# Reading layer 0's first conditioning in four pieces, and running seven panels in four passes over K

## What was changed

The shift and scale of the first norm are read in four pieces, each of 512 shift and 512 scale columns, 16 units a piece. Only the first piece comes before the first panel. The seven panels that ran in two passes of eight K chunks run in four passes of four chunks; DVE adds passes b, c and the last to the eviction of pass a. The panel `glr` moves between the second and third qk panel of the last pass. The order of the input turns is changed so that the chunks of one column group are complete together, they begin at unit 4, and the parameter turns come after the last unit. The sum of the squares before the first mean square is no longer made on GpSimd (which left four matmuls on ones): PE accumulates 16 matmuls on ones. The later conditioning pieces start five items further on. `XIN` lies elsewhere.

```diff
--- before.py
+++ after.py
@@ -37,7 +37,9 @@
 
 ADA_COLS = 1024
 SUPERS = 6 * D // ADA_COLS
-FIRST = (0, 2)
+FIRST = (0,)
+QUARTERS = 4
+PASSES = ("a", "b", "c", "")
 
 C_N1, C_N2, C_BADA = 0, 16, 32
 C_GN, C_CW, C_CB, C_BA, C_BX, C_LAM, C_RN, C_FG, C_AL = 128, 134, 158, 164, 170, 176, 182, 186, 202
@@ -91,11 +93,8 @@
     def out(part, q, k0, nk):
         return Panel(part, l, q, "w_out", l * D + 128 * k0, nk, k0, "M", 256 * q)
 
-    def low_half(p):
-        return Panel(p.kind + "a", l, p.i, p.mat, p.row, KC // 2, 0, p.act, p.col, p.width, p.widths)
-
-    def high_half(p):
-        return Panel(p.kind, l, p.i, p.mat, p.row + D // 2, KC // 2, KC // 2, p.act, p.col, p.width, p.widths)
+    def quarter(p, q):
+        return Panel(p.kind + PASSES[q], l, p.i, p.mat, p.row + D // 4 * q, KC // 4, KC // 4 * q, p.act, p.col, p.width, p.widths)
 
     mix = [w_in("qk", i, 192 * i, 192, ((0, DK), (DK, DK))) for i in range(4)]
     mix += [w_in("glr", 0, 1536, RANK, ((0, 128),))]
@@ -104,7 +103,7 @@
         mix += blocks(block, col, n)
     if l == 0:
         split = mix[0:4] + mix[5:8]
-        mix = [low_half(p) for p in split] + [high_half(p) if p in split else p for p in mix]
+        mix = [quarter(p, q) for q in range(3) for p in split] + [quarter(p, 3) if p in split else p for p in mix[0:2] + mix[4:5] + mix[2:4] + mix[5:]]
     for part, k0, nk in (("outG", 0, 4), ("outL", 4, 8), ("outR", 12, 4)):
         mix += [out(part, q, k0, nk) for q in range(8)]
     ffn, first = [], 0
@@ -131,9 +130,9 @@
 
             supers = []
             if (l, half) == (0, 0):
-                supers = [((0, 1), -1, (8, 2, 2, 2, 2)), ((0, 3), 5, (3, 3, 3, 3, 2, 2))]
-                supers += [((0, 4), 14, (0, 2) * 7 + (2,)), ((0, 5), 30, (0, 2) * 7 + (2,))]
-                supers += [((0, 6 + j), 46 + 13 * j, (0, 2, 2) * 4) for j in range(6)]
+                supers = [((0, 1), -1, (5, 3, 3, 3, 2)), ((0, 2), 5, (2, 2, 3, 3, 3, 3)), ((0, 3), 12, (2, 2, 3, 3, 3, 3))]
+                supers += [((0, 4), 19, (0, 2) * 7 + (2,)), ((0, 5), 35, (0, 2) * 7 + (2,))]
+                supers += [((0, 6 + j), 51 + 13 * j, (0, 2, 2) * 4) for j in range(6)]
             elif half == 1 and l + 1 < DEPTH:
                 supers = [((l + 1, s), 21 * s, (0, 2, 0, 2, 0, 2, 0, 2, 0, 0) * 2) for s in range(SUPERS)]
             beside = {}
@@ -201,7 +200,7 @@
 def job_table():
 
     par = [f"par{i}" for i in range(7)]
-    order = [(0, "c")] + [(0, f"x{t}_{k}") for t in range(3) for k in range(4)] + [(0, n) for n in par] + [(0, "ss1")]
+    order = [(0, "c")] + [(0, f"x{t}_{k}") for k in range(4) for t in range(3)] + [(0, n) for n in par] + [(0, "ss1")]
     order += [(0, f"first{s}") for s in FIRST]
     for l in range(DEPTH):
         order += [(l, n) for n in mixer_jobs()] + [(l, f"hist{j}") for j in range(3)] + [(l, "ss2")]
@@ -222,7 +221,7 @@
                                                         ("rkvs", "_0"), ("rqk", ""))]
     table = {}
     for l in range(DEPTH):
-        at = panels["z", l, 8].end
+        at = panels["z", l, 8].end if l else panels["qk", l, 3].end
         for name in mixer_jobs():
             if name == "lev0_0":
                 at = panels["z", l, 12].end
@@ -293,7 +292,7 @@
         BLK = T * 4
         n_at = m_at - 2 * KC * BLK
         l_at = m_at - KC * BLK
-        XIN = at("XIN", [P, 3, D], f32, n_at)
+        XIN = at("XIN", [P, 3, D], f32, m_at + 4096)
         SROWS = at("SROWS", [P, len(FIRST), 256], f32, m_at)
         CIN = at("CIN", [9, D], f32, z_at + 34 * BLK)
         SQ = at("SQ", [P, KC, T], f32, l_at)
@@ -494,9 +493,12 @@
                     else:
                         sp.wait_ge(split_ready, freed_at)
                 if kind == "A":
-                    row, col = a * D + P * (b % KC), ADA_COLS * (b // KC)
-                    sp.dma_start(RAW[:, i % 4].rearrange("p c n -> p (c n)"),
-                                 w_ada[row:row + P, col:col + ADA_COLS]).then_inc(raw_loaded[i % 4], 16)
+                    row, s = a * D + P * (b % KC), b // KC
+                    if s < QUARTERS:
+                        src = w_ada[row:row + P, 0:2 * D].rearrange("p (h q n) -> p h q n", h=2, q=QUARTERS)[:, :, s, :]
+                    else:
+                        src = w_ada[row:row + P, ADA_COLS * s:ADA_COLS * s + ADA_COLS].rearrange("p (h n) -> p h n", h=2)
+                    sp.dma_start(RAW[:, i % 4].rearrange("p (h c) n -> p h (c n)", h=2), src).then_inc(raw_loaded[i % 4], 16)
                 else:
                     row = a.row + 512 * b
                     src = WEIGHTS[a.mat][row:row + 512, a.col:a.col + a.width].rearrange("(c p) n -> p c n", p=P)
@@ -552,7 +554,6 @@
                 pool.dma_start(XIN[:, t, :], I["x_prompt"][0, 128 * t:128 * t + 128, :]).then_inc(inputs_in, 16)
             pool.dma_start(XIN[0:64, 2, :], I["x_sample"].rearrange("b t d -> (b t) d")).then_inc(inputs_in, 16)
             params(0)
-            sum_squares(0)
             for l in range(DEPTH):
 
                 hold(hn_ready, 32 * l + 16)
@@ -903,13 +904,13 @@
             A(CACT[:, :, 0:9], bank("c", 0)[:, 0:144].rearrange("p (k s) -> p k s", k=KC), ACT.Silu).then_inc(freed("c", 0), 1)
             signal(c_ready)
 
+            for i in range(8):
+                if i % 2 == 0:
+                    act.wait_ge(x_first, i // 2 + 1)
+                squares(i)
             for j in range(len(FIRST)):
                 act.wait_ge(ada_used, KC * (j + 1))
                 A(SROWS[:, j], PS[:, j, 0:256], ACT.Copy).then_inc(rows_ready, 1)
-                if j == 0:
-                    act.wait_ge(x_first, 1)
-                    for i in range(8):
-                        squares(i)
             root(1)
 
             for l in range(DEPTH):
@@ -917,10 +918,11 @@
                     hn_all(l, 0, SC1, SH1, PANEL["qk", l, 0].end - 14)
                 else:
                     his_below(LOOK)
-                    hn_his(0, 0, SC1, SH1, range(4), lambda i: his_below(2 * i + 2))
-                    start = PANEL["za", 0, 12].end - LOOK
-                    his_to(start)
-                    hn_his(0, 0, SC1, SH1, range(4, 8), lambda i: his_to(start + 2 * i - 6))
+                    hn_his(0, 0, SC1, SH1, range(2), lambda i: his_below(2 * i + 2))
+                    for q in range(1, QUARTERS):
+                        start = PANEL["z" + PASSES[q - 1], 0, 12].end - LOOK
+                        his_to(start)
+                        hn_his(0, 0, SC1, SH1, range(2 * q, 2 * q + 2), lambda i: his_to(start + 2 * (i - 2 * q) + 2))
                 gla(l)
                 lru(l)
                 ret(l)
@@ -982,10 +984,10 @@
                     drain()
 
             def add_half(p):
-                low, src = PANEL[p.kind + "a", p.l, p.i], pair_of(p)
+                low, src = PANEL["za" if p.kind[0] == "z" else "qka", p.l, p.i], pair_of(p)
                 dve.wait_ge(split_used, p.end)
                 dve.wait_ge(*evicted(low))
-                if p.kind == "qk":
+                if p.kind[0] == "q":
                     z = Z[0:DK, 2 * p.i:2 * p.i + 2, :]
                     V.scalar_tensor_tensor(z, src[0:DK, :, 0:T], QSCALE if p.i < 2 else 1.0, z,
                                            ALU.mult, ALU.add).then_inc(pair_free[p.n % 2], 1)
@@ -993,19 +995,25 @@
                     z = Z[:, p.i:p.i + 2, :]
                     V.tensor_tensor(z, src[:, :, 0:T], z, ALU.add).then_inc(pair_free[p.n % 2], 1)
 
-            def scale_by(sc, c):
+            def scale_by(sc, c, n=8):
                 drain()
-                V.scalar_tensor_tensor(MOD[:, sc:sc + 8, :], MOD[:, sc:sc + 8, :], 1.0,
-                                       PAR[:, c:c + 8].unsqueeze(2).broadcast_to([P, 8, 9]), ALU.add, ALU.mult)
+                V.scalar_tensor_tensor(MOD[:, sc:sc + n, :], MOD[:, sc:sc + n, :], 1.0,
+                                       PAR[:, c:c + n].unsqueeze(2).broadcast_to([P, n, 9]), ALU.add, ALU.mult)
                 drain()
 
             def modulation(l, s, src, done):
+                if s < QUARTERS:
+                    c = slice(4 * s, 4 * s + 4)
+                    V.tensor_tensor(MOD[:, 0:32, :].rearrange("p (h c) s -> p h c s", h=2)[:, :, c, :],
+                                    src.rearrange("p (h c s) -> p h c s", h=2, c=4),
+                                    PAR[:, C_BADA:C_BADA + 32].rearrange("p (h c) -> p h c", h=2)[:, :, c].unsqueeze(3)
+                                    .broadcast_to([P, 2, 4, 9]), ALU.add).then_inc(done, 1)
+                    scale_by(SC1 + 4 * s, C_N1 + 4 * s, 4)
+                    return
                 first = mod_at(l, s)
                 V.tensor_tensor(MOD[:, first:first + 8, :], src.rearrange("p (m s) -> p m s", s=9),
                                 PAR[:, C_BADA + 8 * s:C_BADA + 8 * s + 8].unsqueeze(2).broadcast_to([P, 8, 9]),
                                 ALU.add).then_inc(done, 1)
-                if s in (2, 3):
```

(39 more changed lines are left out.)

## The program it belongs to

```python
def _run_group(x, c, ...):
    c_act = jax.nn.silu(c)
    for l in range(DEPTH):                                   # 2 layers
        mod = c_act @ w_ada[l] + b_ada[l]                    # w_ada[l] is 2048 x 12288
        sh1, sc1, g1, sh2, sc2, g2 = jnp.split(mod, 6, axis=-1)
        hn = _rmsnorm(x, norm1_g[l]) * (1 + sc1[:, None]) + sh1[:, None]
        m, ... = _token_mixers(hn, ..., w_in[l], ..., w_out[l])   # z = hn @ w_in, three head groups, mixed @ w_out
        x = x + g1[:, None] * m
        hn = _rmsnorm(x, norm2_g[l]) * (1 + sc2[:, None]) + sh2[:, None]
        f, ... = _conv_ffn(hn, ..., ffn_w_up[l], ..., ffn_w_down[l])
        x = x + g2[:, None] * f
    y = _rmsnorm(x, final_g)
```

## The kernel as it stood

| | before |
|---|---|
| median of 3 runs | 3503.85 us (3501.37 to 3511.33) |
| the profiled execution's own time | 3504.13 us |
| span of the profile | 3502.3 us |
| PE busy | 3335.8 us (95%) |
| DVE busy | 1947.6 us (56%) |
| ACT busy | 1424.8 us (41%) |
| mean DMA rate | 185 GB/s |
| PE waiting for A units, 0 to 250 us | 28.4 us in 33 waits |

### Profiler output for the unedited kernel

How to read it: one execution, slowest core, us unless ns; L and a number is a source line. 1 busy time by engine, 2 the same in 40 slices (tenths; PEclk the granted TensorE clock), 3 DMA queues, 4 the chain that set the end, 5 groups by cost and what they waited for, 6 DMA issues and landing times.

```text
span 3502.3 us, 58323 instructions
## 1 busy us (share of the span) xinstructions
PE 3335.8 (95%) x23904; PEld 3077.9 (88%) x23904; DVE 1947.6 (56%) x3768; ACT 1424.8 (41%) x2454; POOL 144.8 (4%) x189
## 2 busy tenths in 40 slices
PE   6989999898999999999998999999899999999998
PEld 2778877788999999999988998889799999999997
DVE  2445543557565455544556556556776646655664
ACT  1334334335443334333435453353454434443443
POOL 2000010002000000000001000101100000000001
PEclk7999999999999999999999999999999999999999
DMA  8766676864777777777763444435344444444443
GB/s 303 249 202 202 204 228 198 271 216 154 231 227 234 235 231 236 231 236 233 232 216 121 128 136 121 119 103 175 114 140 150 151 150 151 150 149 149 150 144 112
DMA packets 484122, 646.41 MB, mean 185 GB/s; under 512 B 25742, under 2 KB 427514, under 8 KB 483528
## 3 DMA queue, kind: packets, MB, share of 16 engines
q1 hardware_dynamic: 473472, 608.51, 55.1%
q0 software_dynamic: 10384, 34.17, 3.5%
HBM read 628.10 MB, written 14.49 MB: 183 GB/s over the span
## 4 chain that ended last, share of the span: by engine, by line
PE 87%; DMA 4%; DVE 3%; issue 2%; ACT 2%; DVEq 1%; ACTq 0%; POOL 0%; SPq 0%; POOLq 0%
PE PS L1422 86%; DMA RAW<-in_w_ada 3%; PE PS L1439 1%; PE PS L1426 1%; DVE WLO L963 1%; DMA RAW<-in_w_out 1%; ACT WHI L656 0%; DVEq L954 0%; DVE CY L1165 0%; DVEq L977 0%; DMA RAW<-in_w_in 0%; ACTq L644 0%; DMA KEEP<-in_k_keep 0%; POOL SQ L542 0%; DVE ST L1142 0%
## 5 line engine op out<-in xcount | busy, mean ns | idle before, releaser
L963 DVE TENSOR_TENSOR WLO<-RAW,WHI 128x512 fp32r<-128x512 f32 x1584 | 1057.8, 690 | 1074.4 <-ACT WHI L656 1055.4
L656 ACT ACTIVATE WHI<-RAW 128x512 fp32r<-128x512 f32 x1584 | 976.7, 629 | 1441.0 <-PE PS L1422 1109.3
L1422 PE MATMUL PS<-HH,WHI 128*128 128x320 f32 (+1 forms) x4384 | 1392.0, 318 | 55.2 <-DVE WLO L963 24.6
L1422 PE MATMUL PS<-HL,WHI 128*128 128x320 f32 (+1 forms) x4384 | 1367.8, 312 | 0.0
L1422 PE MATMUL PS<-HH,WLO 128*128 128x320 f32 (+1 forms) x4384 | 1367.4, 312 | 0.0
L1422 PEld LDWEIGHTS PS<-HH,WHI 128*128 128x128 f32 (+1 forms) x4384 | 828.5, 189 | 121.1 <-issue 80.3
L1422 PEld LDWEIGHTS PS<-HL,WHI 128*128 128x128 f32 (+1 forms) x4384 | 828.6, 189 | 0.0
L1422 PEld LDWEIGHTS PS<-HH,WLO 128*128 128x128 f32 (+1 forms) x4384 | 828.1, 189 | 0.0
L1422 PE MATMUL PS<-MH,WHI 128*128 128x320 f32 x1920 | 605.6, 315 | 18.5 <-DVEq L977 9.5
L1422 PE MATMUL PS<-MH,WLO 128*128 128x320 f32 x1920 | 596.8, 311 | 0.0
L1422 PE MATMUL PS<-ML,WHI 128*128 128x320 f32 x1920 | 596.8, 311 | 0.0
(11 more groups left out here) (277 smaller groups left out, 1723.2 us busy)
## 6 DMA issues: line engine op xcount, KB each, us to landing
RAW<-in_w_ada SPq DMA_DIRECT2D x384, 512.0 KB, 4.7
RAW<-in_ffn_w_up SPq DMA_DIRECT2D x352, 512.0 KB, 3.6
RAW<-in_ffn_w_down SPq DMA_DIRECT2D x176, 512.0 KB, 3.6
RAW<-in_w_in SPq DMA_DIRECT2D x160, 512.0 KB, 3.8
RAW<-in_w_out SPq DMA_DIRECT2D x64, 512.0 KB, 3.9
RAW<-in_w_in SPq DMA_DIRECT2D x32, 384.0 KB, 3.8
ST<-in_state_gla POOLq DMA_DIRECT2D x8, 576.0 KB, 5.6
out_gla_s<-ST POOLq DMA_DIRECT2D x8, 576.0 KB, 4.2
```

Source lines behind the costliest of these rows:

```text
L656: A(WHI[:, g % 4], RAW[:, u % 4, c % 4:c % 4 + 2, :], ACT.Copy).then_inc(hi_ready, 1)
L963: V.tensor_tensor(WLO[:, g % 4], RAW[:, u % 4, c % 4:c % 4 + 2, :], WHI[:, g % 4].bitcast(f32), ALU.subtract).then_inc(split_ready, 1)
L1422: return nc.tensor.matmul(out, w, x, start=start, stop=stop)
```

## Forecast, written ahead of the run

PE was taken to set the end, the queue close behind and binding beside the panels. Of 17 us gained at the first panel, a 13 us lead remains, less some 2 us owed; taken as 10 us: 3493 us, range 3480 to 3509.

## On the chip

About level: a run takes 0.27% more time than it did.

The changed kernel takes 3517.44 us in the median of 20 runs (3507.63 to 3524.93), the kernel before 3506.32 us in the same comparison (3501.37 to 3512.95). The ratio is 1.0027, with a 95% interval of 1.0018 to 1.0036: slower by 11 us. A second comparison gave 3510.16 us against 3503.91 us, ratio 1.0020 (1.0010 to 1.0030). The profiled execution took 3517.2 us; its span is 3515.4 us, with PE busy for 3338.2 us (before: 3335.8).

A forecast was written before the change was run, and what follows sets the result against it.

The forecast's parts named there:

- The early start: Before the first panel: 16 units needed, not 32, so the first panel starts near 68 us, 17 us gained.
- The new mean square: Before the first panel: 16 matmuls on ones instead of four, taken as 12 us.
- The moved units: Among the panels: 19 more conditioning units run there, 0.55 us each with the handover, giving back 10 us.
- the lead of 13 us at the last pass: At about 173 us PE has done 19 to 20 items against some 16, 3.7 us each: 13 us ahead.
- the queue bind the stretch: From 68 to 173 us: an item with three units takes PE 5.3 us, its four loads 6.2 us.
- conditioning not yet done: Behind the last pass: later conditioning still owed takes some 2 us off the 13 us lead.
- The strongest way to the other side: Three pass boundaries each leave PE waiting 6 us and drop its clock: about 3515 us; slower given 0.16.
- the 14 extra additions on DVE: In the split passes: these additions and the evictions lie beside PE, with no cost counted.

## Review

### Why the prediction was wrong

The forecast was 3493 us, 10 us faster, in a range of 3480 to 3509 us. The kernel took 3517.44 us against 3506.32 us, ratio 1.0027 (1.0018 to 1.0036), and 1.0020 (1.0010 to 1.0030) in a second comparison: slower by 11 and by 6 us.

**The early start was right and even larger.** The forecast had the first panel near 68 us; it came at 64.3 us against 84.9. The new mean square was put at 12 us and took 10.5.

**The moved units were rightly put at little more than half a microsecond each,** some 10 us for the 19 units that PE has not done when the first panel starts. So the early start was worth some 10 us at that point. The gaps in PE's work up to there fell only from 34.7 us to 28.0; the other 13.9 us of the 20.6 were work not yet done.

**The step that failed is the lead of 13 us at the last pass.** An item is the panel work on one weight unit, 3.7 us of PE. The forecast let the queue bind the stretch until about 173 us, and the last unit of the fourth piece did run at 172.2 us. But it then counted 19 to 20 items done against 16 before. The order of units and items is fixed in the program: ahead of the last of these units stand 18 items, and PE began the 19th at 172.8 us. The kernel before was in its 18th item then, not its 17th, and began its 19th at 179.0 us. So the lead was 6.2 us, and 9.2 us in a second profile of the changed kernel, and not 13. A full queue does not let PE do more items; it makes PE wait in its fixed order. Behind the last pass, where the forecast took off only 2 us for conditioning not yet done, the lead went altogether. At the first up panel, where both kernels have done the same work, the changed one was 7.6 us behind in one profile and 0.7 us in the other.

**The main cause: the conditioning that used to be read ahead of the panels is now read beside them, two to three units to each panel unit, and the queue cannot bring it in time, so that PE waits.** PE's waits for such units between first panel and last pass rose from 4.9 us in 8 waits to 13.4 us in 16 (11.0 us in the second profile), with DMA 0.85 to 0.93 busy from 120 to 180 us. With those units' loads cut to a quarter and PE's work kept, all these waits vanish: the changed kernel takes 3491.3 us against 3504.9 for the kernel before (0.9962, 0.9949 to 0.9976), and the kernel before with the same cut 3494.9 us (0.9970, 0.9958 to 0.9982). The loads beside the panels thus cost 10 us before and 20 to 23 us after the change, by the changed kernel's ratios of 1.0020 and 1.0027; those 10 to 12 us more are at least as large as the whole loss. That the change gains with the loads out of the way is not shown, as the last two intervals overlap.

**At the same time the queue stood still in the start.** At 40.8 us the last of the four buffers was taken, and PE had 7 parameter turns and 16 matmuls on ones to do first. The next load was issued at 54.1 us, and for the last 7.7 us before it the DMA engines moved nothing. The forecast took no account of it. With the first mean square given back to GpSimd and four matmuls, the first panel came at 59.5 us and the ratio was 1.0007 (0.9995 to 1.0020) in place of 1.0020; the intervals overlap, and how much of the difference is the queue's idle time and how much PE's shorter work is not separated.

**The later places of the last six conditioning pieces were not in the sum at all, and what they cost is open.** With these six back at their old items, and the two pieces ahead of them packed to make room, the changed kernel took 1.0001 (0.9992 to 1.0009) of the time before. With the packing alone it took 1.0019 (1.0010 to 1.0028). By these ratios the places are worth 6 to 7 us. But the two ran on different chips, once each, and at the first up panel the profile with the pieces back is 1.7 us ahead of one profile of the changed kernel and 5.2 us behind the other. What the traces do show is that PE idles longer behind the last pass wherever the places are later. From z20, the first panel behind the split ones, to the first up panel it is 49.7 to 54.7 us in seven profiles, against 44.3 to 47.0 us in three with the old places. The same shift in the kernel before cost nothing in all (0.9997, 0.9988 to 1.0006): it idled 6.8 us more there and 4.5 us less until z20, where six units fewer stood beside the panels. In the changed kernel the second to fourth piece fill those items, and the two pieces behind them cannot stand so early. That this is why the shift costs there and not before is argued from single profiles, and not shown.

**The strongest way to the other side, as the forecast named it, was the wrong mechanism with nearly the right time.** It was PE waiting 6 us at each of three pass boundaries for the modulated activations, 3515 us in all. No wait for these activations is in the trace behind the first panel. With the loads cut to a quarter the boundaries and the 14 extra additions on DVE leave 0.9 us of waits up to the start of the last pass. The forecast had the additions wholly beside PE, and that is not quite so: inside the last pass PE waits 3.7 us for one addition in both profiles of the changed kernel, and in the one with thin loads. The kernel before has no such wait, and no run tells why it arose.

**A theory of ours fell too.** We held that the early start was nearly worthless. With two pieces, 32 units, ahead of the first panel and the four passes kept, the first panel came at 89.1 us in place of 63.1 and the time was 3524.8 us against 3510.2 on the same chip: 14.7 of 26.0 us remained. The start is worth 15 us there; the passes, the units beside them, the late mean square and the shifted pieces cost 21 us (1.0069, 1.0053 to 1.0086), and the change as a whole loses the difference.

The smaller transfers are no cause. Reading each unit of the first four pieces as two runs of 512 columns makes packets of 2 KB in place of 4 KB; in the trace from 70 to 175 us the former took 98.5 ns in the mean and the latter, before, 194, so a byte costs the same. The Trainium skill, DMA: Bandwidth & Descriptors, Specifications, puts the least size for full rate at 512 bytes; by that rule, these traces agree. The Trainium skill, DMA: Bandwidth & Descriptors, Specifications, also gives about 358 GB/s as the memory's limit for one core. This trace goes above it: the kernel before moved 393 GB/s in the ten microseconds from 3.5 us and 371 from 62 to 68 us, and the measurement decides. The stretch from 64 to 173 us of the changed kernel moved 268 GB/s. From 60 to 180 us its queue waited 92.8 us for a buffer to come free, and the kernel before 96.4 us. So the ring of four buffers, and not the memory's rate, is the likelier bound there; no run with more buffers or another order shows it.

### What to carry to other kernels

An earlier start that leaves work undone owes it back: price that work where it now stands, and compare the two kernels at a point where nothing is owed. Work that hides behind a load is free only while the buffers can still take loads; if the ring is full, the queue stands idle, here for 7.7 us. And when units are woven into a fixed order, a delay in one is a wait of the engine, never a reordering, so price a denser weave by the loads per item against the item's own time, and check what the shifted tail of the schedule now meets.

### What the runs showed of the hardware

Code that is the same in both kernels, from the first up panel to the end of the trace, took 2669.0 us in the profile of the kernel before and 2674.6 and 2668.9 us in two of the changed kernel. The granted clock was at its lower level, 1.2 GHz, for 48 us of 1900 to 2560 us in the first, 58 in the second and 48 in the third. Over all ten profiles of this case, whose code is the same there, this stretch took 2665.2 to 2674.6 us with 67.6 to 84.8 us of it at the lower clock. From the shortest to the longest it is 9.4 us more with 16 us more at 1.2 GHz, roughly half a microsecond for each. Two executions can thus be 9 us apart behind the same instruction, most of the effect studied here, so that a single profile can show where time goes and not what a change is worth.
